# A two-layer decoder trunk: three projection tiles in a row, and three S5 rounds moved behind the weight splits and the ropes

## The chip, the cores and the metric

The kernel runs on one core of one Trainium2 chip. The time is the device time of one execution in microseconds, and the median of several runs is given. The engines are TensorE (PE, with its weight loads as PEld), VectorE (DVE), ScalarE (ACT), GpSimd (POOL) and SyncE (SP), which only issues transfers here.

## What is computed

Two layers, each a set of parallel head groups and a squared-ReLU MLP, over 256 positions of width 1024. Cut to what matters here:

```python
for layer in range(DEPTH):                       # DEPTH = 2
    h = rms_norm(x, ln1_g[layer])
    (a_q, a_ckv, a_kr, i_q, i_k, i_w, b_u, c_q, c_kv, c_gate) = split(h @ w_in[layer])
    a_out = dsa_mixer(...)   # indexer score: sum over 4 heads of relu(iq . ik) * iw, then top 64
    b_out = s5_mixer(b_u, ...)   # 16 groups of 16 channels, 64 complex states each
    c_out = nsa_mixer(...)   # 8 heads; compressed, selected and window branches
    x = x + concat(rms_norm of each) @ w_out[layer]
    x = x + square(relu(rms_norm(x, ln2_g[layer]) @ w_up[layer])) @ w_down[layer]
return rms_norm(x, final_g)

# in s5_mixer: u projected to complex inputs, then a linear recurrence over the positions
xr, xi = einsum('blgh,gph->lbgp', u, bbr), einsum('blgh,gph->lbgp', u, bbi)
h_t = a * h_(t-1) + x_t          # complex, a = mag * exp(i * theta)
y = Re(C h) + d * u
```

## The kernel before

The program is written out by hand, engine by engine, with semaphores between them. Each engine does its instructions in the order in which the code lists them, so that order is all that sets the schedule. The positions lie in two halves of 128 (`t` = 0, 1).

**The input projection.** The weight matrix comes in five column tiles (`TILES`): tile 0 has 512 columns, tile 1 has 308, tiles 2 and 3 have 512 each and tile 4 has 280. A tile comes in four pieces; piece `n` belongs to tile `n // 4`, and pieces go round a ring of four buffers. Each piece is split in two on its way: ACT copies `raw` to `w_hi` (line 725, called `hi(n)` here), DVE computes `w_lo = raw - w_hi` (line 1037, `lo(n)`), and PE then makes three products of the hi and lo parts, 12 matmuls a piece (line 1392). `hi(n)` waits until PE is done with piece `n - 4`. When a tile is whole, ACT moves it from PSUM to `proj` (line 762, `tile_out`) and counts `tile_sb`.

**The S5 rounds.** The 16 groups are done in four rounds. For round `r`, `bu(r)` on PE makes the input products `uT` times `btab` into the PSUM banks `pb[1]` and `pb[2]`; for `r` > 0 it first waits for `bu_read` of the round before, since the banks are the same. `s5_round(r)` on DVE has ten instructions: four products of the table `et` with the two banks (lines 967 and 1093, "the four products"), two additions of SBUF tiles (line 967, `dtmp<-dtmp`, "the two sums") and four scans (line 1103, `scan`). From round 2 on, the scans first wait until POOL is done with the round two before. POOL then does the six instructions of the round's rotation (lines 519 and 662, 128x512 each), and counts `h_made`.

**What else stands on DVE there.** The rotary embeddings ("ropes", lines 967, 1119, 1126, 1146, 1154) of the indexer and group A (needing tile 1), and those of keys and queries of group C (needing tile 4, through `tile_sb` 5, and for the queries also ACT's copy `cqr`, line 791); the normalised latent `cn` (line 1137); the indexer's score (`isc`, lines 971 and 974, `dtmp<-a_zone`, eight instructions); and `cx`, the windows for the compressed branch (line 1177). After it comes the attention loop of 20 units, in which PE's `c_first` (64 rows of `dtmp,w` at line 1392) waits for `cx`.

**PE behind tile 4.** Its queue holds the indexer's transposes, the transposes `qk(0)`, the indexer's scores, then `cn`, `qk(1)`, `qk(2)` and `qk(3)` (transposes of `cqr`; these wait for the query ropes and for the second of ACT's four relus `rel_sb`, line 836, `a_zone<-pb`), the latent's products `ukv,cT`, `qk(4)` and `qk(5)`, and the attention loop. On ACT the relus stand behind `tile_out(4)`, `cqr`, the copies `iqT` and `ikT` (794, 796), eight copies `kvc` (812), a table load and `gate` (833).

Of the kernel before, what the change touches and what calls it, by code (L numbers as in the profile page):

```python
# [22 lines left out]
PART = 128  # L23
# [111 lines left out]
def trunk(nc, x_in, positions, ln1_g, w_in, kv_norm_g, w_uk, w_uv, s5_lambda_re, s5_lambda_im,  # L135
# [4 lines left out]
    with ctx:  # L140
# [557 lines left out]
        def _(act):  # L698
# [40 lines left out]
            for L in range(DEPTH):  # L739
# [61 lines left out]
                def transposed(i):  # L801

                    act.wait_ge(qk_ps.sem, qk_ps.at(L, i + 1))
                    src, what = pb[QK_BANK[i]], QK[i]
                    if what in (0, 1):
                        m = act.activation(cqT[:, 2 * what:2 * what + 2, :].rearrange("p a b -> p (a b)"), src[:],
                                           ACT.Copy)
                    elif what == 2:
                        for kv in range(2):
                            for g in range(2):  # L810
                                for par in range(2):
                                    m = act.activation(
                                        kvc[64 * par:64 * par + 64, kv, g, :],
                                        src[64 * g:64 * g + 64, kv * SEQ + par:(kv + 1) * SEQ:2], ACT.Copy)
                                    if (kv, g, par) != (1, 1, 1):
                                        step(m, False)
                    elif what in (3, 4):
                        m = act.activation(cqrT[:, 2 * (what - 3):2 * (what - 3) + 2, :].rearrange("p a b -> p (a b)"),
                                           src[:], ACT.Copy)
                    elif what == 6:  # L820
                        m = act.activation(aqT.rearrange("p a b -> p (a b)"), src[:], ACT.Copy)
                    else:
                        for g in range(2):
                            dst = kT[:, :, g, :] if what == 5 else akT[:, g::2, :]
                            m = act.activation(dst, src[:].rearrange("p (b n) -> p b n", b=2), ACT.Copy,
                                               scale=mhalf[:, g:g + 1])
                            if g == 0:
                                step(m, False)
                    qk_sb.by(m)
# [8 lines left out]
                cT_sb.by(act.activation(cT[:], pb[3][:, 0:SEQ], ACT.Copy, scale=kvg[:]))  # L838
                for i in range(1, 4):
                    transposed(i)  # L840
                for t in range(TT):
                    act.wait_ge(kv_ps.sem, kv_ps.at(L, t + 1))
                    step(act.activation(ak[:, t, :, ROT:HD], pb[1 + t][:, 0:192].rearrange("p (h n) -> p h n", h=4),
                                        ACT.Copy), False)
                    vsrc = pb[1 + t][:, 192:448].rearrange("p (a b d) -> p b a d", b=2, d=HD)
                    step(act.activation(av[:, t, 0::2, 0:HD], vsrc[:, 0], ACT.Copy), False)
                    kv_sb.by(act.activation(av[:, t, 1::2, HD:PART], vsrc[:, 1], ACT.Copy))
                for i in range(4, 6):
                    transposed(i)
                for br, o in ((0, O_VS), (1, O_VW)):  # L850
                    step(act.activation(vpad[:, :, br, :, 64:128],
                                        proj[:, :, o:o + 128].rearrange("p t (g d) -> p t g d", g=2), ACT.Copy), False)
# [110 lines left out]
        def _(dve):  # L963
# [68 lines left out]
            for L in range(DEPTH):  # L1032
# [95 lines left out]
                dve.wait_ge(roped.sem, roped.at(L, 2))  # L1128
                for n in range(12, 16):
                    lo(n)  # L1130
                s5_round(1)
                for n in range(16, 20):
                    lo(n)
                s5_round(2)
                dve.wait_ge(r_made.sem, r_made.at(L, 2))
                for t in range(TT):
                    m = dve.tensor_scalar(cn[:, t, :], proj[:, t, O_CKV:O_CKV + A_RANK], rkv[:, t:t + 1], None, ALU.mult)
# [15 lines left out]
                A, B = rope(None, heads_of(proj, O_CQ, 8, HD)[:, :, :, 0:ROT], 8, rc, rs, HALF)  # L1153
                roped.by(dve.tensor_tensor(heads_of(cqr, 0, 8, HD)[:, :, :, 0:ROT], A, B, ALU.add))
                dve.wait_ge(roped.sem, roped.at(L, 4))
                s5_round(3)


# [228 lines left out]
        def _(pe):  # L1387
# [12 lines left out]
            for L in range(DEPTH):  # L1400
# [78 lines left out]

                bu(0)  # L1480
                tile(2)
                bu(1)
                tile(3)
                bu(2)
                tile(4)
                bu(3)
                def qk(i, blocks):

                    for b, src in enumerate(blocks):
                        for t in range(TT):  # L1490
                            m = pe.transpose(pb[QK_BANK[i]][:, b * SEQ + t * PART:b * SEQ + (t + 1) * PART],
                                             src[:, t], ident[:])
                    qk_ps.by(m)

                def cols(t, off):
                    return t[:, :, off:off + PART]
# [23 lines left out]
                qk(2, [cols(cqr, 0), cols(cqr, PART)])  # L1520
                qk(3, [cols(cqr, 2 * PART), cols(cqr, 3 * PART)])

                pe.wait_ge(cT_sb.sem, cT_sb.at(L, 1))
                pe.wait_ge(bu_read.sem, bu_read.at(L, ROUNDS))
                for t in range(TT):
                    kv_ps.by(mm(pb[1 + t][:, 0:448], cT[:, t * PART:(t + 1) * PART], ukv[:], True, True))
                pe.wait_ge(rel_sb.sem, rel_sb.at(L, 4))
                qk(4, [cols(proj, O_CQ), cols(proj, O_CQ + PART)])
                qk(5, [cols(proj, O_CQ + 2 * PART), cols(proj, O_CQ + 3 * PART)])
                pe.wait_ge(qk_sb.sem, qk_sb.at(L, 4))  # L1530
                pe.wait_ge(kv_sb.sem, kv_sb.at(L, 2))

# [214 lines left out]
```

## Time and profile before

| | us |
|---|---|
| median of 3 runs | 819.73 |
| lowest, highest | 818.63, 819.82 |
| the profiled execution | 819.89 |
| its span, first to last instruction | 818.1 |

A profile shows one execution. A row of a timeline gives the start and the duration of one instruction, or of several alike in a row (x4), and in brackets the idle time of the engine just before and who ended it. PE rows in single precision count more than once for each matmul of the program: `bu` has four matmuls and shows x8. The granted clock is that of TensorE as a share of 2.4 GHz.

### The profile page before, as it was taken

The numbers are of one execution on the slowest core, as the hardware profiler recorded it, in microseconds if no ns is written. First come the engines' busy times: TensorE is split into PE (matmuls) and PEld (weight loads), VectorE is DVE, ScalarE is ACT, GpSimd is POOL, SyncE is SP. The second block draws the span as 40 slices with busy tenths as digits, with TensorE's granted clock in tenths as the row PEclk, the third lists the DMA queues.
The fourth block names the chain that finished last, engine by engine and source line by source line (L and its number), as shares of the span: only waits on it lengthen the run. The fifth ranks groups of instructions, "written<-read, shape, count | busy, mean of one in ns | idle before, by whom it ended". The sixth has DMA issues, their size and how long they took to land.

```text
span 818.1 us, 11010 instructions
## 1 busy us (share of the span) xinstructions
PE 690.3 (84%) x4016; PEld 607.5 (74%) x4016; DVE 524.9 (64%) x924; ACT 361.6 (44%) x654; POOL 324.3 (40%) x499
## 2 busy tenths in 40 slices
PE   0766384597998999999999967499898999999994
PEld 0665373476888889999987856387687999999983
DVE  4463999768456455577556999948637545555553
ACT  0542044146736355444445526237645444444441
POOL 3289996336415628999400137325510000000000
PEclk9988696689999999999999989679999999999998
DMA  6741230001036985665564423001115666566542
GB/s 170 145 149 57 57 103 0 1 26 48 31 103 129 216 266 183 188 191 187 186 192 121 156 59 101 1 1 52 36 44 180 181 191 194 181 188 193 184 131 78
DMA packets 63208, 100.27 MB, mean 123 GB/s; under 512 B 22577, under 2 KB 27233, under 8 KB 63153
## 3 DMA queue, kind: packets, MB, share of 16 engines
q1 hardware_dynamic: 55696, 97.40, 39.1%
q0 software_dynamic: 1200, 2.01, 2.1%
q10 hardware_dynamic: 6256, 0.15, 0.5%
q8 instruction: 32, 0.52, 0.3%
q14 instruction: 24, 0.19, 0.1%
HBM read 98.49 MB, written 1.05 MB: 122 GB/s over the span
## 4 chain that ended last, share of the span: by engine, by line
PE 57%; DVE 23%; issue 6%; POOL 5%; ACT 4%; DMA 3%; ACTq 2%; DVEq 0%; POOLq 0%
PE pb L1392 57%; DVE dtmp L967 5%; DVE w_lo L1037 4%; DVE scan L1103 2%; DMA raw<-in_w_down 2%; ACTq L383 2%; DVE dtmp L974 1%; DVE x L974 1%; DVE btab L1304 1%; DMA braw<-in_s_b_im 1%; ACT w_hi L725 1%; POOL e L519 1%; POOL bt L519 1%; DVE h_lo L974 1%; DVE top L1188 1%
## 5 line engine op out<-in xcount | busy, mean ns | idle before, releaser
L1037 DVE TENSOR_TENSOR w_lo<-raw,w_hi 128x1024 fp32r<-128x1024 f32 (+2 forms) x176 | 220.3, 1269 | 148.6 <-ACT w_hi L725 148.3
L725 ACT ACTIVATE w_hi<-raw 128x1024 fp32r<-128x1024 f32 (+2 forms) x184 | 188.1, 1027 | 262.2 <-PE pb L1392 242.1
L1392 PE MATMUL pb<-h_hi,w_hi 128*128 128x256 f32 x512 | 145.7, 285 | 3.9 <-DVE w_lo L1037 2.1
L1392 PE MATMUL pb<-h_hi,w_lo 128*128 128x256 f32 x512 | 145.6, 284 | 0.0
L1392 PE MATMUL pb<-h_lo,w_hi 128*128 128x256 f32 x512 | 145.5, 284 | 0.0
L523 POOL TENSOR_SCALAR pst<-stat 128x2 f32<-128x2 f32 (+1 forms) x11 | 2.8, 254 | 307.5 <-ACT proj L729 278.7
L1392 PE MATMUL pb<-w_hi,h_hi 128*128 128x512 f32 (+2 forms) x224 | 86.7, 387 | 25.5 <-DVE w_lo L1037 20.4
L1392 PEld LDWEIGHTS pb<-h_hi,w_hi 128*128 128x128 f32 x512 | 98.9, 193 | 5.2 <-issue 2.5
L1392 PE MATMUL pb<-w_hi,z_hi 128*128 128x512 f32 x256 | 99.8, 390 | 0.0
L1392 PE MATMUL pb<-w_hi,z_lo 128*128 128x512 f32 x256 | 99.8, 390 | 0.0
L1392 PE MATMUL pb<-w_lo,z_hi 128*128 128x512 f32 x256 | 99.6, 389 | 0.0
L1392 PEld LDWEIGHTS pb<-h_hi,w_lo 128*128 128x128 f32 x512 | 99.0, 193 | 0.4
L1392 PEld LDWEIGHTS pb<-h_lo,w_hi 128*128 128x128 f32 x512 | 99.0, 193 | 0.0
L1392 PE MATMUL pb<-w_hi,h_lo 128*128 128x512 f32 (+2 forms) x224 | 84.0, 375 | 0.0
L1392 PE MATMUL pb<-w_lo,h_hi 128*128 128x512 f32 (+2 forms) x224 | 83.9, 374 | 0.0
L677 POOL TENSOR_TENSOR dtmp<-btab,cf 128x128 f32<-128x128 f32 x80 | 41.9, 546 | 78.1 <-DVE cf L1319 55.9
L1392 PEld LDWEIGHTS pb<-w_hi,h_hi 128*128 128x128 f32 x224 | 44.2, 197 | 34.2 <-issue 21.7
L1392 PEld LDWEIGHTS pb<-w_lo,z_hi 128*128 128x128 f32 x256 | 48.1, 188 | 10.1
L1392 PEld LDWEIGHTS pb<-w_hi,z_hi 128*128 128x128 f32 x256 | 48.1, 188 | 9.7
L1392 PEld LDWEIGHTS pb<-w_hi,z_lo 128*128 128x128 f32 x256 | 48.1, 188 | 9.4
L871 ACT ACTIVATE btab<-btab,nmx 128x128 f32<-128x128 f32 x40 | 16.1, 402 | 76.8 <-DVE nmx L1304 76.5
L1392 PEld LDWEIGHTS pb<-w_hi,h_lo 128*128 128x128 f32 x224 | 44.3, 198 | 6.5
(274 smaller groups left out, 1217.6 us busy)
## 6 DMA issues: line engine op xcount, KB each, us to landing
raw<-in_w_up SPq DMA_DIRECT2D x64, 512.0 KB, 4.1
raw<-in_w_down SPq DMA_DIRECT2D x64, 512.0 KB, 4.3
raw<-in_w_in SPq DMA_DIRECT2D x24, 512.0 KB, 4.7
raw<-in_w_out SPq DMA_DIRECT2D x16, 512.0 KB, 3.9
raw<-in_w_in SPq DMA_DIRECT2D x8, 308.0 KB, 3.4
raw<-in_w_in SPq DMA_DIRECT2D x8, 280.0 KB, 3.1
x<-in_x SPq DMA_DIRECT2D x1, 1024.0 KB, 6.6
out<-x SPq DMA_DIRECT2D x2, 512.0 KB, 2.7
```

What stands on the lines that cost most here:

```text
L383: loads.append(queue and queue.dma_start(dst, src).then_inc(s.sem, 16))
L519: step(pool.tensor_tensor(o, a, b, op), wait)
L677: m = pool.tensor_tensor(pn[:, u % 3, a:b], ex[:, u % 3, a:b], cf[:, u % 2, t:t + 1].to_broadcast([PART, b - a]), ALU.mult)
L725: hi_made.by(act.activation(w_hi[:, n % RING, 0:width(n)], raw[:, n % RING, 0:width(n)], ACT.Copy))
L871: step(act.activation(ex[:, i % 3, 0:PART], sc[:, i % 2, 0:PART], ACT.Exp, scale=-1.0, bias=nmx[:, i % 2, 0:1], accum_out=sm[:, i % 3, 0:1 ...
L967: step(dve.tensor_tensor(o, a, b, op), wait)
L974: return dve.scalar_tensor_tensor(out=o, in0=a, scalar=s, in1=b, op0=op0, op1=op1)
L1037: lo_made.by(dve.tensor_tensor(w_lo[:, n % RING, 0:width(n)], raw[:, n % RING, 0:width(n)], w_hi[:, n % RING, 0:width(n)].bitcast(F32), AL ...
L1103: m = dve.tensor_tensor_scan(scan[:, r % 2, i, j * SEQ:(j + 1) * SEQ], mag, dtmp[:, 4 + i, j * SEQ:(j + 1) * SEQ], 0.0, ALU.mult, ALU.add)
L1188: step(dve.max(top8[:, c:c + 8], isc[:, a:b]), False)
L1304: m = dve.tensor_tensor_reduce(sc[:, i % 2, a:b], pb[i % 2][:, a:b], mask[:, a:b], -(HD ** -0.5), 3e38, ALU.add, ALU.min, nmx[:, i % 2, t: ...
L1392: return pe.matmul(o, l, r, start=start, stop=stop, skip_group_check=True)
```

## The change

On PE, tiles 2, 3 and 4 follow each other, where `bu(1)` and `bu(2)` stood between them. `bu(1)` now stands behind tile 4, `bu(2)` behind `qk(3)`, and `bu(3)` behind `qk(5)`, ahead of the latent's products. On DVE, rounds 1 and 2 leave their places ahead of and behind the splits of pieces 16 to 19, and stand in a row with round 3, behind the last rope. On ACT, the copies of `qk(4)` and `qk(5)` come ahead of the latent's copies. POOL and SP keep their order, and no instruction is added or removed. It is the same in both layers.

```diff
@@ block.scalar @@
                 for i in range(1, 4):
                     transposed(i)
+                for i in range(4, 6):
+                    transposed(i)
                 for t in range(TT):
                     act.wait_ge(kv_ps.sem, kv_ps.at(L, t + 1))
...
-                for i in range(4, 6):
-                    transposed(i)
@@ block.vector @@
                 for n in range(12, 16):
                     lo(n)
-                s5_round(1)
                 for n in range(16, 20):
                     lo(n)
-                s5_round(2)
                 dve.wait_ge(r_made.sem, r_made.at(L, 2))
...
                 dve.wait_ge(roped.sem, roped.at(L, 4))
+                s5_round(1)
+                s5_round(2)
                 s5_round(3)
@@ block.tensor @@
                 bu(0)
                 tile(2)
+                tile(3)
+                tile(4)
                 bu(1)
-                tile(3)
-                bu(2)
-                tile(4)
-                bu(3)
...
                 qk(3, [cols(cqr, 2 * PART), cols(cqr, 3 * PART)])
 
+                bu(2)
+                pe.wait_ge(rel_sb.sem, rel_sb.at(L, 4))
+                qk(4, [cols(proj, O_CQ), cols(proj, O_CQ + PART)])
+                qk(5, [cols(proj, O_CQ + 2 * PART), cols(proj, O_CQ + 3 * PART)])
+                bu(3)
                 pe.wait_ge(cT_sb.sem, cT_sb.at(L, 1))
                 pe.wait_ge(bu_read.sem, bu_read.at(L, ROUNDS))
                 for t in range(TT):
                     kv_ps.by(mm(pb[1 + t][:, 0:448], cT[:, t * PART:(t + 1) * PART], ukv[:], True, True))
-                pe.wait_ge(rel_sb.sem, rel_sb.at(L, 4))
-                qk(4, [cols(proj, O_CQ), cols(proj, O_CQ + PART)])
-                qk(5, [cols(proj, O_CQ + 2 * PART), cols(proj, O_CQ + 3 * PART)])
```

On DVE, layer 0, this stood in a row before, from the splits of pieces 12 to 15 to the latent (a scan shows as a scalar-tensor-tensor in these lists):

```order
L1037 TENSOR_TENSOR w_lo<-raw,w_hi 128x1024 x4
L967 TENSOR_TENSOR dtmp<-et,pb 128x512 x3
L1093 TENSOR_TENSOR dtmp<-et,pb 128x512
L967 TENSOR_TENSOR dtmp<-dtmp 128x512 x2
L1103 SCALAR_TENSOR_TENSOR scan<-sp,dtmp 128x256 x4
L1037 TENSOR_TENSOR w_lo<-raw,w_hi 128x560 x4
L967 TENSOR_TENSOR dtmp<-et,pb 128x512 x3
L1093 TENSOR_TENSOR dtmp<-et,pb 128x512
L967 TENSOR_TENSOR dtmp<-dtmp 128x512 x2
L1103 SCALAR_TENSOR_TENSOR scan<-sp,dtmp 128x256 x4
L1137 TENSOR_SCALAR cn<-proj,rkv 128x128 x2
```

And at the same place now, the line numbers being two less from here on:

```order
L1126 TENSOR_TENSOR ak<-dtmp 128x8x16
L1037 TENSOR_TENSOR w_lo<-raw,w_hi 128x1024 x4
L1037 TENSOR_TENSOR w_lo<-raw,w_hi 128x560 x4
L1135 TENSOR_SCALAR cn<-proj,rkv 128x128 x2
L967 TENSOR_TENSOR dtmp<-proj,rc 128x64
```

Nothing stands between the two groups of splits any more; both rounds are behind the last rope, where the four rows of a round now come three times, once for each of rounds 1, 2 and 3.

On PE, layer 0, behind the indexer's scores, before:

```order
L1513 MATMUL pb<-ident,cn 128x128 x2
L1491 MATMUL pb<-ident,proj 128x128 x4
L1491 MATMUL pb<-ident,cqr 128x128 x8
L1392 MATMUL pb<-ukv,cT 128x448 x2
L1491 MATMUL pb<-ident,proj 128x128 x8
L1392 MATMUL pb<-kT,cqrT 128x128
```

And now:

```order
L1511 MATMUL pb<-ident,cn 128x128 x2
L1489 MATMUL pb<-ident,proj 128x128 x4
L1489 MATMUL pb<-ident,cqr 128x128 x8
L1392 MATMUL pb<-uT,btab 128x256 x4
L1489 MATMUL pb<-ident,proj 128x128 x8
L1392 MATMUL pb<-uT,btab 128x256 x4
L1392 MATMUL pb<-ukv,cT 128x448 x2
L1392 MATMUL pb<-kT,cqrT 128x128
```

The inputs of rounds 2 and 3 (`uT,btab`) have moved in behind the query transposes, and the latent's products (`ukv,cT`) behind all of them.

## Rows read from the trace of the kernel before

**Rows 1.** The page: busy time of each engine, and the chain by engine.
```profile
PE 690.3 (84%) x4016; PEld 607.5 (74%) x4016; DVE 524.9 (64%) x924; ACT 361.6 (44%) x654; POOL 324.3 (40%) x499
PE 57%; DVE 23%; issue 6%; POOL 5%; ACT 4%; DMA 3%; ACTq 2%; DVEq 0%; POOLq 0%
```

**Rows 2.** Busy us by stretch: length, PE, PEld, DVE, ACT, POOL; granted clock; DMA.
```profile
74.40:153.50 79.10, 39.99 (x178) 31.28 (x178) 77.83 (x100) 18.80 (x43) 65.70 (x62) 0.76 0.14 42
461.60:529.40 67.80, 46.22 (x221) 37.62 (x219) 66.28 (x101) 23.96 (x49) 34.13 (x26) 0.86 0.22 70
492.00:500.20 8.20, 8.20 (x59) 7.95 (x58) 7.86 (x10) 1.83 (x3) 6.50 (x5) 1.00 0.65 209
500.20:510.00 9.80, 6.31 (x38) 5.11 (x37) 9.63 (x14) 9.34 (x24) 7.70 (x6) 1.00 0.00 1
```

**Rows 3.** Timeline of DVE, layer 1, from the group A rope to the indexer score.
```profile
477.38 0.29 DVE L1126 TENSOR_TENSOR ak<-dtmp 128x128 f32<-128x128 f32 x1
...
482.25 1.88 DVE L967 TENSOR_TENSOR dtmp<-et,pb 128x512 f32<-128x512 f32 x3
...
493.08 1.47 DVE L1037 TENSOR_TENSOR w_lo<-raw,w_hi 128x560 fp32r<-128x560 f32 x1 [0.27 <-ACT w_hi L725]
...
496.97 2.39 DVE L967 TENSOR_TENSOR dtmp<-dtmp 128x512 f32<-128x512 f32 x2
...
504.90 1.17 DVE L1146 TENSOR_TENSOR proj<-dtmp 128x64 f32<-128x64 f32 x1
...
513.79 1.29 DVE L967 TENSOR_TENSOR dtmp<-dtmp 128x512 f32<-128x512 f32 x2
515.12 2.44 DVE L1103 TENSOR_TENSOR_SCAN scan<-sp,dtmp 128x256 f32<-128x256 f32 x4
...
519.30 7.11 DVE L974 SCALAR_TENSOR_TENSOR dtmp<-a_zone,cs,dtmp 128x128 f32<-128x128 f32 x6
```

**Rows 4.** Timeline of PE: layer 0 first, then layer 1.
```profile
76.96 3.78 PE L1392 MATMUL pb<-uT,btab 128*128 128x256 f32 x8 [5.20 <-DVE dtmp L1093]
...
107.09 1.89 PE L1392 MATMUL pb<-uT,btab 128*128 128x256 f32 x8
...
492.11 1.89 PE L1392 MATMUL pb<-uT,btab 128*128 128x256 f32 x8
...
500.01 1.89 PE L1392 MATMUL pb<-uT,btab 128*128 128x256 f32 x8
...
511.30 1.97 PE L1491 MATMUL pb<-ident,cqr 128*128 128x128 f32 x8 [1.70 <-DVE cqr L1154]
...
529.38 7.04 PE L1392 MATMUL pb<-dtmp,w 128*64 128x32 f32 x64 [9.75 <-DVE dtmp L1177]
```

**Rows 5.** Timeline of ACT, layer 1, from the last split to the relus.
```profile
492.37 0.67 ACT L725 ACTIVATE w_hi<-raw 128x560 fp32r<-128x560 f32 x1 [2.05 <-PE pb L1392]
...
500.21 0.88 ACT L762 ACTIVATE proj<-pb,r 128x280 f32<-128x280 f32 x2 [6.01 <-PE pb L1392]
501.12 1.06 ACT L791 ACTIVATE cqr<-proj 128x1024 f32<-128x1024 f32 x1
...
508.01 1.64 ACT L836 ACTIVATE a_zone<-pb 128x384 f32<-128x384 f32 x4
```

**Rows 6.** Timeline of POOL: rotations of round 1 and 3, layer 0; round 3, layer 1.
```profile
116.43 3.46 POOL L519 TENSOR_TENSOR ptmp<-et,scan 128x512 f32<-128x512 f32 x2
...
141.85 2.74 POOL L519 TENSOR_TENSOR ptmp<-et,scan 128x512 f32<-128x512 f32 x2 [7.54 <-DVE scan L1103]
...
517.64 2.75 POOL L519 TENSOR_TENSOR ptmp<-et,scan 128x512 f32<-128x512 f32 x2 [7.54 <-DVE scan L1103]
...
524.55 1.32 POOL L662 TENSOR_TENSOR et<-et,ptmp 128x512 f32<-128x512 f32 x1
```

**Rows 7.** Timeline of DVE, layer 0: sums and scans of round 2.
```profile
116.38 2.38 DVE L967 TENSOR_TENSOR dtmp<-dtmp 128x512 f32<-128x512 f32 x2
118.80 6.46 DVE L1103 TENSOR_TENSOR_SCAN scan<-sp,dtmp 128x256 f32<-128x256 f32 x4
```

## The prediction, written before the changed kernel was run

> **What bounds the kernel now.** The page comes first: PE is the busiest engine and has most of the chain that ended last, but DVE has 23% of it [rows 1], and a share over the whole span says nothing of one stage. So the table by stretches is read next, for the stage that the change touches: from the first round's products to the start of the first compressed product. There DVE is busy for 77.8 of 79.1 us in layer 0 and for 66.3 of 67.8 us in layer 1, while PE is busy for 40.0 and 46.2 us [rows 2]. DVE is the bound, in both layers, and without a gap. The timelines show where this ends: `c_first` on PE stands idle for 9.75 us until DVE's `cx`, and starts at 529.4 [rows 4]. What counts is thus when DVE is done with `cx`. Between the end of round 3 and that start lie 11.8 us of score and windows (517.6 to 529.4, rows 4 and 6), which the change leaves alone. So the question is: when does round 3 end? Before, that is 141.8 in layer 0 and 517.6 in layer 1, where POOL's rotation of round 3 is released [rows 6].
>
> Two things fill DVE's time besides work of its own. First, ACT's `hi` of piece 19 is paced by PE, and starts at 492.4 [rows 5]. Round 1 (from 482.3) lies just in the time in which DVE would wait for pieces 16 to 19; it is left with 0.27 us of idle before the last [rows 3]. Second, DVE slows while POOL works. The two sums take 1.29 us when POOL is idle, and 2.39 us while it rotates [rows 3]; the four scans 2.44 us against 6.46 us [rows 3, 7]. The four products, which read PSUM, take about 2.5 us either way (482.25 and the next row).
>
> **The change, part by part.** No instruction is added, so it is all a matter of what lies beside what. I follow layer 1, then shift the steps to layer 0.
>
> 1. Splits of pieces 12 to 15 and the start of tile 3: nothing ahead of them on DVE or PE moves but `bu(1)`, which lay in a gap of PE. Worth 0.
> 2. Splits of 16 to 19: each now waits for ACT, which waits for PE's piece four earlier. The last still starts at 493.1, as before. The rounds' 6.3 us are gone from ahead of it, but DVE idles in their place: round 1 has lost its cover, and its price falls due later.
> 3. Tile 4 on PE: without `bu(2)` (1.9 us, from 492.1) it starts at 492.1 and takes the 6.4 us of before (the 7.9 us from 492.1 to 500.0 [rows 4] less about 1.5 us of start-to-start time of `bu`). It ends at 498.5, 1.5 us sooner. ACT moves it by 499.4, at 0.88 us [rows 5]. DVE has done `cn` and idles for some 5 us until then: round 2's cover is lost too.
> 4. Ropes of group C: POOL is idle now. Before, they ended at 511.3 [rows 4], with single steps of 1.17 us [rows 3] where one of like kind took 0.29 us with POOL idle [rows 3]. Two small ropes of about 0.75 us and a large one of 1.3 us make 2.9 us (an estimate; 7.9 us if nothing gets faster, as they took before). They end at 502.3. The copy `cqr`, 1.06 us [rows 5], is there by 500.6.
> 5. Round 1: `bu(1)` is done at 500.4, so DVE goes straight on: 2.5 + 1.3 + 2.44 us = 6.3 us, to 508.6.
> 6. **The new wait.** Round 2 needs `bu(2)`, and that stands on PE behind `qk(2)` and `qk(3)`, which wait for ACT's second relu. The relus start 8.0 us after the end of tile 4 (508.0 less 500.0 [rows 4, 5]) and the second is done 0.8 us later; now that is 507.3. The eight transposes take 1.1 us at full clock, and 1.97 us as they ran at half of it [rows 4]; `bu(2)` has 1.9 to 3.8 us [rows 4]. The clock was granted in full for the 9.8 us behind tile 4 [rows 2]. I take 511.0, nearer the full clock, with 510.1 and 512.9 as ends. DVE waits for W = 2.4 us (1.5 to 4.3).
> 7. Round 2 from 511.0, beside POOL's rotation of round 1 (508.6 to some 517.7: 8.2 us alone, from 517.64 to 525.87 [rows 6], and more with DVE in its way, 3.46 for 2.74 us in its first two). Products 2.5 us, sums 2.4 us, one scan of 1.6 us, three of 0.6 us: 8.4 us, to 519.4.
> 8. Round 3 follows at once (`bu(3)` waited for the products of round 2, and was ready 3 us ahead). Beside it POOL rotates round 2, all of it. The products hide in it, the sums take 2.4 us, and of the scans between two and four are slowed: 9.5 to 11.4 us (the latter by rows 7); I take 10.3 us, since POOL has some 9.5 us of work. It ends at 529.7, where it ended at 517.6: **12.1 us later**.
> 9. The score meets the rotation of round 3 as before, 7.1 us for six of its instructions [rows 3], so nothing is won or lost there. The latent's products and copies, now behind `bu(3)`, are done at about 526, and the attention loop starts only after 540: hidden.
>
> Layer 0: tile 3 ends at 107.1 [rows 4], tile 4 at 113.5, ropes at 117.4, round 1 at 123.7, `bu(2)` at 126.1, round 2 at 134.5, and round 3 at 144.8 against 141.8: **3.0 us later**. It costs less here since more was slowed before: the scans of round 2 took 6.46 us [rows 7], and POOL was busy for 65.7 of 79.1 us [rows 2].
>
> The sum is 12.1 + 3.0 = 15.1 us on the profiled execution's 819.89 us, which stands 0.16 us above the median: 834.8 us.
>
> The same in a formula, for the two layers together: the shift is 2W + 4X - 27.1 us, where X is the mean of rounds 2 and 3. The 27.1 us are what lies between the end of round 1 as worked out and the old end of round 3 (9.0 and 18.1 us). With W = 2.4 and X = 9.35 it gives 15.1 us.
>
> **Two rules weighed.** The slowed sums and scans each read two SBUF tiles, and the products, unslowed, read one and a PSUM bank [rows 3, 7]. The Trainium skill (SBUF — State Buffer, "Who interferes with whom") says just this of VectorE and GpSimd: an instruction with two SBUF inputs and a GpSimd one that reads SBUF exclude each other whole. Taken to the letter, the 8.2 us of POOL and the 3.7 us of DVE would add up to about 12 us for round 3, and the sum would be some 3 us larger.
>
> In the stretch of tile 4 the granted clock was 1.00, with `bu(2)` at its head [rows 2, 4]. The Trainium skill (TensorE: Matmul & The Clock Gate, "Loop structure matters more than you think") advises keeping matmuls back to back so that the clock stays up, which speaks for three tiles in a row. By it something would be won where the clock had sunk between them; by the row there is nothing to win there, and the sum takes nothing.
>
> **The rivals.**
> - *POOL does not slow the moved rounds* (8%). If rounds 2 and 3 ran in 6.3 us each, the shift is 4.8 + 25.2 - 27.1 = 2.9 us: 822.6 us. For it: with POOL idle a round did run in 6.3 us (from 511.3 to 517.6). Against it: rows 3 and 7 show the slowing whenever POOL rotates, and a rotation (8.2 us) is longer than a round.
> - *Faster: the freed ropes and splits give back more than the idle costs* (4%). In layer 0 DVE was slowed nearly all along. If neither the wait on `bu(2)` nor POOL held the rounds up, the shift is 25.2 - 27.1 = -1.9 us: 817.8 us. It decides at 2W + 4X = 27.1 us: with X = 6.3 the wait must be under 1 us, and with W = 2.4, X under 5.6 us, less than a round takes alone.
> - *All of rounds 2 and 3 is slowed* (8%). X = 11.4 us gives 4.8 + 45.6 - 27.1 = 23.3 us: 843.0 us.
> - *The later start is met by a warmer PE* (4%). `c_first` takes 7.04 us at half clock behind its gap [rows 4]. Nearer PE work could have it at full clock, 3.5 us less in each layer: 15.1 - 7.0, so 827.8 us. Against it: the idle gap ahead of it stays as long.
> - *It makes no difference* (2%): the stage has slack that I don't see, 819.7 us. Rows 2 speak against it.
>
> **How the numbers follow.** The forecast has 74%; its own ends are 11.7 us (`bu(2)` at full clock, round 3 in 9.5 us) and 20 us (half clock, 11.4 us), so 831.4 to 840 us. For 8 times in 10 I reach down to part of the warmer and unslowed cases and a little above: 826 to 841 us. Over 0.2% (1.6 us, about what can be told from no change here) faster has 4%, within it 3% (the last rival, and a little of the first), slower 93%.
>
> **What would show it.** In the profile after: DVE idles between the splits of pieces 16 to 19 (about 2 us before each) and some 5 us ahead of the ropes; the ropes take about 3 us; DVE waits for PE 1.5 to 4.3 us ahead of round 2's products; round 3's scans are slowed; `c_first` starts 3 us later in layer 0, and 15 us later in layer 1 (12 of its own); behind it all is as before. It is wrong if DVE does not idle ahead of piece 17, or if rounds 2 and 3 take 6.3 us.

## The result, and the profile after

| | before | after |
|---|---|---|
| median, us | 819.18 (4 runs) | 834.06 (4 runs) |
| lowest, highest | 817.25, 819.82 | 831.64, 837.76 |
| the profiled execution | 819.89 | 837.76 |
| its span | 818.1 | 836.0 |

The ratio is 1.0195, with a 95% interval of 1.0174 to 1.0216, which is 14 to 18 us: slower, and by the two medians about 15 us (their quotient is 1.018). Whether it is more than 2% stays open. The profiled execution of after is the slowest of its four, so its 17.9 us of difference hold about 3 us that the medians don't.

The page of the changed kernel, busy time and chain by engine, answers to [rows 1]:

```profile
PE 687.1 (82%) x4016; PEld 605.9 (72%) x4016; DVE 513.9 (61%) x924; ACT 361.1 (43%) x654; POOL 321.8 (38%) x499
PE 60%; DVE 19%; issue 6%; ACT 5%; POOL 4%; DMA 3%; ACTq 2%; DVEq 0%; POOLq 0%
```

DVE does the same 924 instructions in 11.0 us less than before, and yet the kernel is slower. The stretches of the two stages, from the first round's products to `c_first`, say how both can be (columns as in [rows 2]: stretch, length, PE, PEld, DVE, ACT, POOL, granted clock, DMA). The last three are tile 3 in layer 0 with the first matmuls of tile 4, the end of tile 3 and tile 4 in layer 1, and what follows them:

```profile
74.90:158.60 83.70, 36.85 (x178) 29.61 (x178) 69.89 (x100) 18.37 (x43) 64.09 (x62) 0.76 0.14 39
465.70:545.60 79.90, 46.58 (x221) 37.26 (x219) 63.49 (x101) 23.76 (x49) 33.60 (x26) 0.80 0.19 60
95.20:109.50 14.30, 14.24 (x52) 11.58 (x53) 7.57 (x6) 2.16 (x4) 13.80 (x14) 0.78 0.57 156
492.00:502.20 10.20, 10.20 (x68) 9.50 (x67) 2.15 (x5) 2.50 (x4) 0.00 (x0) 1.00 0.53 179
502.20:514.00 11.80, 9.08 (x58) 7.87 (x57) 8.78 (x22) 11.17 (x27) 1.50 (x2) 1.00 0.00 1
```

Before, DVE had 1.3 us of idle time in the first stage and 1.5 us in the second (length less busy time, [rows 2]). Now it has 13.8 and 16.4 us. Idle time has grown by 27.4 us and busy time has shrunk by 10.8 us, so the two stages are 16.6 us longer together. The engine that sets the end does its work faster, and waits more than it gains.

Where the idle time lies is told by the timeline of DVE in layer 1 (start, duration, what; in brackets the idle time just before and who ended it). It answers to [rows 3]:

```profile
488.80 0.74 DVE L1037 TENSOR_TENSOR w_lo<-raw,w_hi 128x560 fp32r<-128x560 f32 x1 [2.33 <-ACT w_hi L725]
...
496.97 0.74 DVE L1037 TENSOR_TENSOR w_lo<-raw,w_hi 128x560 fp32r<-128x560 f32 x1 [1.98 <-ACT w_hi L725]
...
503.29 0.23 DVE L967 TENSOR_TENSOR dtmp<-proj,rc 128x64 f32<-128x64 f32 x1 [5.18 <-ACT proj L762]
...
506.06 1.88 DVE L967 TENSOR_TENSOR dtmp<-et,pb 128x512 f32<-128x512 f32 x3
...
508.58 1.30 DVE L967 TENSOR_TENSOR dtmp<-dtmp 128x512 f32<-128x512 f32 x2
509.91 2.44 DVE L1103 TENSOR_TENSOR_SCAN scan<-sp,dtmp 128x256 f32<-128x256 f32 x4
514.09 1.88 DVE L967 TENSOR_TENSOR dtmp<-et,pb 128x512 f32<-128x512 f32 x3 [1.74 <-issue]
...
516.60 3.38 DVE L967 TENSOR_TENSOR dtmp<-dtmp 128x512 f32<-128x512 f32 x2
520.01 3.38 DVE L1103 TENSOR_TENSOR_SCAN scan<-sp,dtmp 128x256 f32<-128x256 f32 x4
523.43 1.88 DVE L967 TENSOR_TENSOR dtmp<-et,pb 128x512 f32<-128x512 f32 x3
...
528.35 5.43 DVE L1103 TENSOR_TENSOR_SCAN scan<-sp,dtmp 128x256 f32<-128x256 f32 x4
...
535.50 7.11 DVE L974 SCALAR_TENSOR_TENSOR dtmp<-a_zone,cs,dtmp 128x128 f32<-128x128 f32 x6
```

There are three kinds of wait. The four splits of pieces 16 to 19 wait 2.0 to 2.3 us each for ACT (8.3 us together), the ropes wait 5.18 us for tile 4, and round 2 waits 1.74 us. What of this was there before? Of the splits' idle time 0.27 us in [rows 3], since round 1 lay in it. The wait ahead of round 2 is put down to "issue", that is, to nothing that the profile shows. It is the wait for `bu(2)`, as the rows of PE show (layer 0 first, then layer 1; they answer to [rows 4]):

```profile
95.26 0.77 PE L1392 MATMUL pb<-w_hi,h_hi 128*128 128x512 f32 x1 [22.97 <-DVE w_lo L1037]
...
109.10 0.29 PE L1392 MATMUL pb<-w_hi,h_hi 128*128 128x280 f32 x1
...
115.28 1.89 PE L1392 MATMUL pb<-uT,btab 128*128 128x256 f32 x8
...
496.01 0.29 PE L1392 MATMUL pb<-w_hi,h_hi 128*128 128x280 f32 x1
...
502.18 1.89 PE L1392 MATMUL pb<-uT,btab 128*128 128x256 f32 x8
...
511.20 1.06 PE L1489 MATMUL pb<-ident,cqr 128*128 128x128 f32 x8 [1.22 <-ACT a_zone L836]
512.10 1.89 PE L1392 MATMUL pb<-uT,btab 128*128 128x256 f32 x8
...
516.62 1.99 PE L1392 MATMUL pb<-uT,btab 128*128 128x256 f32 x8 [1.75 <-DVE dtmp L1093]
526.06 3.33 PE L1392 MATMUL pb<-ukv,cT 128*128 128x448 f32 x4 [7.44 <-DVE dtmp L1093]
...
545.58 7.04 PE L1392 MATMUL pb<-dtmp,w 128*64 128x32 f32 x64 [12.45 <-DVE dtmp L1177]
```

The rows of 280 columns are the first of tile 4, so tile 3 of layer 0 lasts 13.8 us (95.26 to 109.10), and tile 4 lasts 6.2 us in both layers. `bu(2)` runs from 512.10 to 513.99, behind `qk(2)` and `qk(3)`, which waited 1.22 us for a relu of ACT; round 2 starts at 514.09. `c_first` still stands 12.45 us until `cx`, and takes the 7.04 us of before.

ACT in layer 1, its last split, tile 4's move and the relus, answers to [rows 5]:

```profile
496.26 0.67 ACT L725 ACTIVATE w_hi<-raw 128x560 fp32r<-128x560 f32 x1 [2.05 <-PE pb L1392]
...
502.38 0.88 ACT L762 ACTIVATE proj<-pb,r 128x280 f32<-128x280 f32 x2 [4.29 <-PE pb L1392]
...
510.18 1.64 ACT L836 ACTIVATE a_zone<-pb 128x384 f32<-128x384 f32 x4
```

And POOL in layer 1, the first two instructions of the rotations of rounds 1, 2 and 3, and the last of round 2, answers to [rows 6]:

```profile
512.43 2.63 POOL L519 TENSOR_TENSOR ptmp<-et,scan 128x512 f32<-128x512 f32 x2 [32.09 <-DVE scan L1103]
...
523.47 2.62 POOL L519 TENSOR_TENSOR ptmp<-et,scan 128x512 f32<-128x512 f32 x2 [2.38 <-DVE scan L1103]
...
531.13 1.53 POOL L662 TENSOR_TENSOR et<-et,ptmp 128x512 f32<-128x512 f32 x1
533.86 2.73 POOL L519 TENSOR_TENSOR ptmp<-et,scan 128x512 f32<-128x512 f32 x2 [1.21 <-DVE scan L1103]
```

POOL had nothing to do for 32.09 us, through the splits and the ropes that it used to slow, and then works side by side with rounds 2 and 3. Round 1, with POOL idle, takes 6.3 us; round 2 takes 9.3 us (514.09 to 523.43) and round 3 10.4 us (to 533.82).

Layer 0 is the same picture. Its DVE rows stand beside [rows 7]; the ropes start at 116.39, 3.51 us behind `cn`:

```profile
101.52 0.89 DVE L1037 TENSOR_TENSOR w_lo<-raw,w_hi 128x560 fp32r<-128x560 f32 x1 [1.62 <-ACT w_hi L725]
...
116.39 0.23 DVE L967 TENSOR_TENSOR dtmp<-proj,rc 128x64 f32<-128x64 f32 x1 [3.51 <-ACT proj L762]
...
127.18 1.88 DVE L967 TENSOR_TENSOR dtmp<-et,pb 128x512 f32<-128x512 f32 x3 [1.75 <-issue]
...
141.42 5.43 DVE L1103 TENSOR_TENSOR_SCAN scan<-sp,dtmp 128x256 f32<-128x256 f32 x4
```

The account in the profiled executions: the stage of layer 1 is 12.1 us longer and that of layer 0 is 4.5 us longer, 16.6 us together. The other 1.3 us of the 17.9 lie outside the two stages.

### The profile page after: what moved, and what is told of

It is laid out like the page before. It is cut to its first block, busy times and chain, and to the rows that moved or that the text cites. A ratio compares the mean times of both kernels' runs of the same rounds, so it can differ in the third digit from the quotient of the medians.

```text
span 836.0 us, 11006 instructions
## 1 busy us (share of the span) xinstructions
PE 687.1 (82%) x4016; PEld 605.9 (72%) x4016; DVE 513.9 (61%) x924; ACT 361.1 (43%) x654; POOL 321.8 (38%) x499
## 4 chain that ended last, share of the span: by engine, by line
PE 60%; DVE 19%; issue 6%; ACT 5%; POOL 4%; DMA 3%; ACTq 2%; DVEq 0%; POOLq 0%
PE pb L1392 59%; DVE dtmp L967 4%; DVE scan L1103 3%; DVE w_lo L1037 3%; DMA raw<-in_w_down 2%; ACTq L383 2%; DMA braw<-in_s_b_im 1%; DVE dtmp L974 1%; DVE x L974 1%; DVE btab L1304 1%; ACT w_hi L725 1%; POOL e L519 1%; POOL bt L519 1%; DVE h_lo L974 1%; DVE top L1188 1%
## 5 line engine op out<-in xcount | busy, mean ns | idle before, releaser
L1037 DVE TENSOR_TENSOR w_lo<-raw,w_hi 128x1024 fp32r<-128x1024 f32 (+2 forms) x176 | 214.9, 1236 | 162.3 <-ACT w_hi L725 162.1
L1392 PE MATMUL pb<-w_hi,h_hi 128*128 128x512 f32 (+2 forms) x224 | 86.7, 387 | 34.9 <-DVE w_lo L1037 31.1
L1392 PEld LDWEIGHTS pb<-w_lo,h_hi 128*128 128x128 f32 x224 | 44.3, 198 | 7.2
```

Of the source, the lines that this page charges most:

```text
L1037: lo_made.by(dve.tensor_tensor(w_lo[:, n % RING, 0:width(n)], raw[:, n % RING, 0:width(n)], w_hi[:, n % RING, 0:width(n)].bitcast(F32), AL ...
L1392: return pe.matmul(o, l, r, start=start, stop=stop, skip_group_check=True)
```

## The experiments

The theory: the 6.3 us of round 1 stood in time in which DVE waits anyway, and moving it uncovers that time; moving round 2 costs little by itself; what is given back is POOL's slowing of DVE. The rivals, case by case, are in the expectations. "Tile 3" and the other names are those of the code.

One table first, for all runs. The stages are measured from the first round's products to `c_first`, both layers added, from the view by stretches of each kernel's one profile. Idle is their length less DVE's busy time.

| kernel | median, us | ratio (95%) | both stages | DVE busy | DVE idle |
|---|---|---|---|---|---|
| before | 819.18 | 1 | 147.0 | 144.2 | 2.8 |
| after | 834.06 | 1.0195 (1.0174 to 1.0216) | 163.6 | 133.4 | 30.2 |
| e1_bu2_early | 832.73 | 1.0179 (1.0156 to 1.0203) | 161.3 | 135.0 | 26.3 |
| e9_bu1_in_place | 833.58 | 1.0201 (1.0168 to 1.0235) | 162.0 | 132.6 | 29.4 |
| e2_round1_back | 820.85 | 1.0031 (1.0016 to 1.0046) | 148.9 | 139.3 | 9.6 |
| e3_round1_back_bu3_early | 819.57 | 1.0012 (0.9993 to 1.0030) | 148.3 | 141.4 | 6.9 |
| e6_qk45_alone | 817.98 | 1.0005 (0.9994 to 1.0016) | 147.0 | 144.4 | 2.6 |
| e4_after_no_rotation | 812.24 | 0.9939 (0.9921 to 0.9956) | 142.4 | 111.3 | 31.1 |
| e5_before_no_rotation | 785.28 | 0.9607 (0.9592 to 0.9622) | 116.0 | 112.0 | 4.0 |
| e11_after_a_ropes_later | 823.34 | 1.0069 (1.0050 to 1.0087) | 152.7 | 139.5 | 13.2 |
| e7_round1_back_cx_first | 807.66 | 0.9893 (0.9852 to 0.9933) | 137.5 | | |
| e8_before_cx_first | 806.38 | 0.9863 (0.9841 to 0.9884) | 135.6 | | |
| e10_best_guess | 807.89 | 0.9872 (0.9854 to 0.9891) | 137.0 | | |

Each ratio is against before on the same chip in the same rounds (818.56 us for e1, e9, e2 and e3; 817.52 for e4 to e7; 818.52 for e8, e10 and e11). In the last three rows the score is no longer ahead of `c_first`, so busy time isn't comparable.

### e1_bu2_early: the wait for `bu(2)` taken away

```diff
                 qk(1, [cols(proj, O_KS), cols(proj, O_KW)])
+                bu(2)
...
                 qk(3, [cols(cqr, 2 * PART), cols(cqr, 3 * PART)])
-                bu(2)
```

> The changed kernel, with bu(2) on PE moved from behind qk(3) to behind qk(1), so ahead of the wait for ACT's second relu. Theory (DVE's end decides, and the wait for bu(2), 1.75 us in each layer, is one term of it): the wait ahead of round 2's products is gone, but POOL's rotation of round 1 keeps its place, so that one more scan is slowed; round 3 ends 0.7 us sooner in each layer, about 1.4 us in all, 832.6 us. Rival (the wait is a full term): 3.5 us less, 830.5 us. Rival (the wait is covered by POOL's slowing alone): no change, 834 us.

Measured: 832.73 us, 1.0179. DVE in layer 1, round 2:

```profile
509.90 1.88 DVE L967 TENSOR_TENSOR dtmp<-et,pb 128x512 f32<-128x512 f32 x3
...
512.42 2.39 DVE L967 TENSOR_TENSOR dtmp<-dtmp 128x512 f32<-128x512 f32 x2
514.85 5.42 DVE L1103 TENSOR_TENSOR_SCAN scan<-sp,dtmp 128x256 f32<-128x256 f32 x4
```

The wait is gone, as the missing bracket shows, and with it goes the doubt about the row that was put down to "issue". But the scans now take 5.42 us where they took 3.38, since round 2 has moved up into POOL's rotation of round 1. Of the 1.74 us only some 0.7 us are won in a layer: round 2 and its wait took 11.1 us (512.35 to 523.43), and now take 10.4. The medians lie 1.3 us apart, as the theory had it (832.6 us), but that is no more than the intervals are wide. The rival at 830.5 us lies below the interval; the one at 834 us lies within it, and falls by the trace alone. The wait is a small term.

### e9_bu1_in_place: `bu(1)` back in PE's gap

```diff
                 tile(2)
+                bu(1)
                 tile(3)
                 tile(4)
-                bu(1)
```

> The changed kernel, with bu(1) on PE alone put back ahead of tile 3; DVE, ACT and POOL as in the changed kernel. In layer 0 of the changed kernel tile 3 took 14.3 us where it took 12.4 us before, 5.6 us of it at half clock against 2.7 us, after 23 us of idle PE that bu(1) had split before. Theory (bu(1) in the gap brings the clock up sooner): tile 3 of layer 0 takes 12.4 us again, nothing else moves, 1.9 us less: 832.2 us. Rival (how long the half clock lasts varies by itself from run to run): tile 3 takes between 12.4 and 14.3 us with or without bu(1), and the median stays at 834 us.

Measured: 833.58 us, 1.0201 (1.0168 to 1.0235). The interval (832.3 to 837.8 us) begins at the theory's 832.2 us and holds the rival's 834 us, so the median hardly tells them apart. The trace tells a little more. PE, layer 0, where tile 3 starts:

```profile
77.70 3.78 PE L1392 MATMUL pb<-uT,btab 128*128 128x256 f32 x8 [5.20 <-DVE dtmp L1093]
...
95.49 0.77 PE L1392 MATMUL pb<-w_hi,h_hi 128*128 128x512 f32 x1 [14.01 <-DVE w_lo L1037]
```

The gap of 22.97 us ahead of tile 3 is back to 14.01 us, and the stage of layer 0 is 82.3 instead of 83.7 us long. This is taken up under what was not expected.

### e2_round1_back and e3_round1_back_bu3_early: only round 2 moved

e2, on PE and on DVE, in which the inputs of rounds 1 and 2 are back ahead of where they are needed:

```diff
@@ block.vector @@
                 for n in range(12, 16):
                     lo(n)
+                s5_round(1)
                 for n in range(16, 20):
                     lo(n)
...
-                s5_round(1)
                 s5_round(2)
                 s5_round(3)
@@ block.tensor @@
                 tile(2)
+                bu(1)
                 tile(3)
                 tile(4)
-                bu(1)
+                bu(2)
...
                 qk(3, [cols(cqr, 2 * PART), cols(cqr, 3 * PART)])
-                bu(2)
```

e3 is e2 with `bu(3)` moved up from behind `qk(5)` to behind `qk(1)`.

> The changed kernel with round 1 alone put back: bu(1) ahead of tile 3, round 1 on DVE ahead of the splits of pieces 16 to 19, bu(2) right behind tile 4; rounds 2 and 3 stay behind the ropes. Theory (what was lost is mostly the cover of round 1, which fitted the time in which DVE waits for the pieces): round 3 ends 2.8 us later than before the change in layer 1 (ropes end at 502.3, round 2 at 508.6, a wait of 4.3 us for bu(3), and a round 3 half slowed) and 0.5 us sooner in layer 0: 821.5 us. Rival (what costs is that rounds stand behind the ropes at all and meet POOL's rotations): two of three rounds are still there, so some 10 of the 15 us stay: 829 us.

> As the kernel with round 1 put back, and bu(3) on PE moved from behind qk(5) to behind qk(1). Theory: the wait for bu(3) is gone in layer 1, but round 3 then has POOL's rotation of round 2 beside it in full (10.3 us): 518.9 against 517.6 in layer 1, 0.5 us sooner in layer 0, 820.0 us, the same as before the change within its noise. Rival (slowing by POOL is what was lost): rounds 2 and 3 in a row keep it, 824 us or more.

Measured: 820.85 us, 1.0031 (1.0016 to 1.0046), and 819.57 us, 1.0012 (0.9993 to 1.0030). The two stages of e2:

```profile
75.30:154.90 79.60, 38.93 (x179) 30.34 (x179) 76.94 (x100) 18.24 (x43) 65.19 (x62) 0.76 0.14 41
463.20:532.50 69.30, 44.68 (x220) 36.05 (x219) 62.38 (x101) 23.64 (x49) 34.20 (x26) 0.87 0.21 69
```

And its DVE in layer 1:

```profile
490.10 6.00 DVE L1037 TENSOR_TENSOR w_lo<-raw,w_hi 128x560 fp32r<-128x560 f32 x4
...
512.27 1.88 DVE L967 TENSOR_TENSOR dtmp<-et,pb 128x512 f32<-128x512 f32 x3 [2.61 <-issue]
```

With round 1 back, the four splits stand in one row without idle time. They take 6.00 us instead of four times 0.74, because POOL's rotation of round 1 runs beside them again; yet the stages are 14.7 us shorter than in the changed kernel. So nearly all of the loss goes with round 1: 1.0195 less 1.0031 is 1.6% of 818.56 us, 13.4 us. Some 1 to 2 us of that belong to the wait for `bu(2)`, since e2 also has `bu(2)` right behind tile 4 (e1 took the same wait away for 1.3 us). Moving round 2 costs the other 2.5 us, part of which is the wait that `bu(3)` causes behind `qk(5)` (2.61 us); e3 takes that wait away and is at a time that can't be told from before.

### e6_qk45_alone: the part that should do nothing

```diff
@@ block.tensor @@
+                pe.wait_ge(rel_sb.sem, rel_sb.at(L, 4))
+                qk(4, [cols(proj, O_CQ), cols(proj, O_CQ + PART)])
+                qk(5, [cols(proj, O_CQ + 2 * PART), cols(proj, O_CQ + 3 * PART)])
                 pe.wait_ge(cT_sb.sem, cT_sb.at(L, 1))
                 pe.wait_ge(bu_read.sem, bu_read.at(L, ROUNDS))
                 for t in range(TT):
                     kv_ps.by(mm(pb[1 + t][:, 0:448], cT[:, t * PART:(t + 1) * PART], ukv[:], True, True))
-                pe.wait_ge(rel_sb.sem, rel_sb.at(L, 4))
-                qk(4, [cols(proj, O_CQ), cols(proj, O_CQ + PART)])
-                qk(5, [cols(proj, O_CQ + 2 * PART), cols(proj, O_CQ + 3 * PART)])
```

This is the kernel before, with the copies of `qk(4)` and `qk(5)` on ACT moved up too, as in the change.

> The kernel before the change with only the part on the query transposes: qk(4) and qk(5) ahead of the latent's products on PE, and their copies ahead of the latent's on ACT. Theory: both are done some 10 us before DVE's cx releases c_first; no change, 818.6 us. Rival (the copies' order reaches the attention loop): over 1 us either way.

Measured: 817.98 us, 1.0005 (0.9994 to 1.0016), and stages of 147.0 us, as before. The order of the transposes and the latent's products is worth nothing here: `c_first` waits for `cx` all the same.

### e4_after_no_rotation and e5_before_no_rotation: both kernels without three of POOL's rotations

In both, the rotations of rounds 0, 1 and 2 are cut to one small instruction, which leaves the S5 output of those rounds unrotated; POOL's other work and the rotation of round 3 stay:

```diff
+                    if r < ROUNDS - 1:
+                        h_made.by(pool.tensor_tensor(ptmp[:, 0, 0:8], es[:, 0:8], gi[:, 0:8], ALU.mult))
+                        pool.wait_ge(h_made.sem, h_made.at(L, r + 1))
+                        continue
```

> The changed kernel with POOL's rotations of rounds 0 to 2 left out in both layers (six 128x512 instructions each, one of eight elements stands in; the S5 output is then not the reference's); round 3's rotation stays. Theory: rounds 2 and 3 run in 6.3 us each instead of 9.3 and 10.4 us, the wait for bu(2) of 1.7 us stays: 7.1 us less in each layer, 820 us. Rival (DVE's slowing is not from POOL): rounds 2 and 3 keep 9 to 10 us, 834 us.

> The kernel before the change, with the same rotations of rounds 0 to 2 left out. Theory (two effects of opposite sign: the lost cover costs two rounds, and the change pays part of it back since the ropes and in layer 0 the splits and round 2 are no longer slowed by POOL): 16 us less in layer 0 and 7.3 us less in layer 1, 795 us, so that without rotations the change costs 25 us instead of 15. Rival (the rounds in a row lose by being slowed by POOL): without rotations the two orders are equal, so this kernel is within 3 us of the changed one without rotations, 817 to 823 us.

Measured: 812.24 us for the changed kernel (0.9939) and 785.28 us for the one before (0.9607). The two stages of e4:

```profile
75.10:151.00 75.90, 37.37 (x179) 29.94 (x179) 61.03 (x100) 18.66 (x44) 39.77 (x47) 0.73 0.14 43
456.80:523.30 66.50, 46.31 (x220) 36.97 (x218) 50.27 (x101) 23.74 (x49) 9.40 (x11) 0.84 0.23 72
```

And of e5:

```profile
74.50:138.20 63.70, 36.63 (x179) 30.04 (x179) 61.90 (x100) 18.02 (x43) 40.51 (x47) 0.78 0.16 52
443.70:496.00 52.30, 41.52 (x221) 34.66 (x220) 50.11 (x101) 23.42 (x49) 9.90 (x11) 0.97 0.27 91
```

This is the run that splits the loss. Without those rotations DVE is busy for 111.3 and 112.0 us, nearly the same in both orders, and the changed order idles 27.1 us more (31.1 against 4.0). So the uncovered time, with the new wait for `bu(2)` in it (1.74 us in each layer), is worth 27 us, and the two medians lie 27.0 us apart; 25 was expected. With the rotations in, the kernels lie 14.9 us apart, since the changed order then saves 10.8 us of DVE's slowing. 27.1 less 10.8 is 16.3 us, against the 16.6 us of the stages.

Both absolute times were missed: the kernels came out 8 and 10 us faster than expected. The trace of e4 shows the larger part of it: in layer 1 the ropes of the indexer and group A, between the scans of round 0 and piece 12, take 3.7 us (463.1 to 466.8), where they take 9.7 us beside POOL's rotation of round 0 (472.1 to 481.8 in the changed kernel). These 6 us were in neither expectation. The rest isn't accounted for.

### e11_after_a_ropes_later: other work as cover

In the changed kernel, DVE's ropes of the indexer and of group A are moved from ahead of the splits of pieces 12 to 15 to behind them, so that they, and no longer nothing, lie in the wait for pieces 16 to 19:

```diff
                 s5_round(0)
 
+                for n in range(12, 16):
+                    lo(n)
                 dve.wait_ge(tile_sb.sem, tile_sb.at(L, 2))
...
                 dve.wait_ge(roped.sem, roped.at(L, 2))
-                for n in range(12, 16):
-                    lo(n)
                 for n in range(16, 20):
                     lo(n)
```

> The changed kernel with the ropes of the indexer and of group A on DVE (some 10 us in both layers) moved from ahead of the splits of pieces 12 to 15 to behind them, so that tile 3 starts sooner and the ropes lie where DVE idles between the splits of 16 to 19. Theory (the change costs by idle time of DVE that nothing fills): tile 3 and all behind it come some 9 us sooner in each layer, less a few us since the splits and ropes still meet POOL; 816 to 820 us, most of the loss given back with the rounds left where the change put them. Rival (the loss is in rounds 1 to 3 in a row behind the ropes): the rounds are still there, so 830 us or more.

Measured: 823.34 us, 1.0069 (1.0050 to 1.0087), above the range of the theory and far below the rival. DVE in layer 1:

```profile
466.95 7.95 DVE L1037 TENSOR_TENSOR w_lo<-raw,w_hi 128x1024 fp32r<-128x1024 f32 x4
...
489.90 0.23 DVE L967 TENSOR_TENSOR dtmp<-proj,rc 128x64 f32<-128x64 f32 x1 [5.17 <-ACT proj L762]
```

The splits of pieces 16 to 19 no longer wait at all in layer 1 (four in 2.70 us from 481.64), though the ropes of group C still wait for tile 4. By the table the idle time falls by 17.0 us, and busy time grows by 6.1. Net 10.9 us in the stages, 10.3 us by the two ratios. The growth is all in layer 0 (76.03 for 69.89 us), where the ropes of group C now stand beside POOL's rotation of round 0 and take 8.0 us (107.93 to 115.88) instead of 2.8. In layer 1 it comes out even (63.50 and 63.49 us): the splits of pieces 12 to 15, which took 4.63 us, now meet that rotation and take 7.95 us, and the ropes, which stood beside it, come behind most of it and take 6.8 us for 9.7. The cover is what counts, whatever work it is made of; and what is moved under it changes its own neighbour on POOL too.

### e8_before_cx_first, e7_round1_back_cx_first and e10_best_guess: a version that beats both

`c_first` waits for `cx`, and the score stands ahead of it on DVE though nothing on PE's way to `c_first` needs it. e8 is the kernel before with the two swapped; e7 is the same swap in e3; e10 is e7 with the ropes moved as in e11.

```diff
-                for h in range(I_HEADS):
-                    dve.wait_ge(rel_sb.sem, rel_sb.at(L, h + 1))
...
-                tt(isc, isc, cmask[:], ALU.add)
...
                 dve.wait_ge(qk_sb.sem, qk_sb.at(L, 1))
...
+                for h in range(I_HEADS):
+                    dve.wait_ge(rel_sb.sem, rel_sb.at(L, h + 1))
...
+                tt(isc, isc, cmask[:], ALU.add)
```

> The kernel before the change with only the windows cx moved ahead of the indexer's score on DVE. Theory (c_first waits for cx alone): as in the kernel with round 1 back, where this edit took 819.6 us to 807.7 us; 11 to 12 us less, 806 us. Rival (it needs the rounds behind the ropes): less than half of that, 812 us or more.

> The kernel with round 1 back and bu(3) early, and on DVE the windows cx ahead of the indexer's score. Theory (c_first waits for DVE alone, and behind its start DVE idles for 4.3 us in each layer while PE makes the compressed products): the eight score instructions then lie beside c_first's 7 us, DVE's idle 4.3 us go, 8.6 us less: 811 us. Rival (something else than cx holds c_first or the units behind it): under 3 us less, 817 us or more.

> Round 1 back, bu(3) early, cx ahead of the score, and the ropes of the indexer and of group A behind the splits of pieces 12 to 15. Theory: DVE still has 4 us of idle ahead of the group C ropes in this order, and tile 3 waits for DVE's ropes; with them moved tile 3 starts some 9 us sooner and round 3 ends 7 us sooner in layer 1 and 3 us sooner in layer 0: 798 us. Rival (DVE is busy throughout, so an order gains nothing): 807.7 us, as without the ropes moved.

Measured: 806.38 us (0.9863), 807.66 us (0.9893) and 807.89 us (0.9872). DVE of e8 in layer 1:

```profile
510.26 5.80 DVE L1165 TENSOR_TENSOR dtmp<-kvc,posT 128x120 f32<-128x120 f32 x7
...
517.65 3.20 DVE L974 SCALAR_TENSOR_TENSOR dtmp<-a_zone,cs,dtmp 128x128 f32<-128x128 f32 x6
```

By the ratios, swapping wins 11.2 us in the kernel before (e8, as expected) and 9.7 us in the other order (e7 against e3; by the medians 11.9 us, and the stages are 10.8 us shorter). e7 was expected at 811 us: the direction held, and it won more than the 8.6 us of its theory. It does not win the whole score (about 9.5 us a layer), since whichever of the two comes first meets POOL's rotation of round 3: seven windows take 5.80 us instead of the 2.00 us that they take at 543.52 in the changed kernel, while the six steps of the score fall from 7.11 to 3.20 us. e8 is 1.4% faster than the kernel before and 3.3% faster than the changed one.

e10 was expected at 798 us, and its rival, no gain, held. Its stages are 137.0 us long against 137.5 in e7: in layer 1 the splits of pieces 12 to 15 take 7.92 us beside POOL, and those of 16 to 19 take 5.96 us. The moved ropes fill next to none of the waits that are left (DVE idles for 6.9 us in these stages, against 7.1 in e7); they only change places under POOL with the splits.

## Why the prediction was right, and where it was off

The time, 834.06 us against 834.8, came out by the mechanism that was written down. That the two lie within 1 us is in part luck: in the profiled executions the stages lengthened by 16.6 us and the whole by 17.9 us, where 15.1 had been written down. Step by step:

- **What bounds the stage.** Right. In all kernels with the score in its place `c_first` waited for `cx`, and the length of the two stages moved with the medians: 16.6 and 14.9 us (after), 5.7 and 4.8 us (e11), 1.9 and 2.3 us (e2).
- **Step 1, "Worth 0".** Right in layer 1. In layer 0 it missed a term: tile 3 took 13.8 us where it took 12.4 before (94.7 to 107.1), since more of its matmuls ran at the lower clock (1.2 GHz): the granted clock was 0.78 on average in the 14.3 us from 95.2, behind an idle gap of 22.97 us, and 0.88 in the 12.4 us of before, where `bu(1)` lay in the gap. Whether the gap was the reason stays open (see the last section). It ended at 109.1 instead of 107.1; 0.5 us of that is an earlier shift of the whole layer.
- **Step 2, uncovered splits.** Right: 8.3 and 7.3 us of idle time where there had been next to none. By e2 and the pair e4, e5 this is nearly the change's whole weight.
- **Step 3, tile 4.** It took 6.2 us in both layers, for 6.4; DVE then idled 5.18 and 3.51 us for the "some 5 us".
- **Steps 4 and 5.** Right: the ropes took 2.8 us for 2.9, round 1 took 6.3 us.
- **Step 6, the wait.** Mis-sized: W = 2.4 us, measured 1.74 and 1.75, inside 1.5 to 4.3. The granted clock was 1.00 up to 514.0, so that `bu(2)` and the transposes ran at the short end of their bounds.
- **Step 7, round 2.** Mis-sized: 8.4 us, measured 9.3. The scans were right (3.4 us), the two sums took 3.38 us where 2.4 was taken from [rows 3]. In e1, where they stand 1.7 us earlier against the rotation, the same two sums take 2.39 us. The 8.2 us of POOL that this step calls "alone" were not: that rotation ran beside the score [rows 3, 6], and no run here shows a rotation with no such work beside it.
- **Step 8, round 3.** 10.3 us, measured 10.4.
- **Step 9.** Right: the score took 7.11 us again, and the latent's products were done long ahead of `c_first`.

In layer 1 the misses cancel: ropes and round 1 come 0.4 us sooner than written (against the start of piece 12's split), the wait is 0.7 us shorter, round 2 is 0.9 us longer and round 3 0.1 us longer: 12.1 us predicted, 12.1 measured. In layer 0 they don't: 3.0 us predicted, 4.5 measured, and the difference is tile 3 (1.5 us), less 0.2 us for tile 4, less 0.7 us of wait, plus 0.9 us of round 2. By the formula, with W = 1.74 and X = 9.86, the shift is 15.8 us, and the stages have 16.6. One sum of the prediction is off: its upper end, with W = 4.3 us and rounds of 8.4 and 11.4 us, is 21.1 us by the formula and not 20; the measured W and X lie well below it.

The rivals: *POOL does not slow the moved rounds* falls by the scans of 5.43 us, and by e4, in which each moved round takes 6.3 us without the rotation. *Faster* falls by the same X. *All of rounds 2 and 3 is slowed* would need X = 11.4. *A warmer PE* falls by the row of `c_first`, 7.04 us before and after, at a granted clock of 0.50 both times. *No difference* falls by the ratio.

Of the rules that were weighed, the one on a port shared by VectorE and GpSimd gave 3 us more if taken to the letter, about 12 us for round 3. Round 3 took 10.4 us. Its sums and scans took 7.8 us (2.37 and 5.43) for 3.7 alone, while POOL needed 9.2 us (523.47 to 532.66) for a rotation that takes 8.2 beside the score: they hold each other up, but the whole sum of their times does not come out. By the Trainium skill (SBUF — State Buffer, "Who interferes with whom"), one waits while the other has the port. The trace agrees on which instructions do it, since the products, with one SBUF input, stay at 2.5 us in every round; it does not bear out the adding up of whole rounds and rotations. The clock was full through tile 4 in both layers, before and after, so three tiles in a row had nothing to win there.

## What to carry to other kernels

Before moving work on the engine that bounds a stage, look at what it would be doing otherwise in that place: work that stands in a wait which another engine sets is free there, and costs nearly its full time anywhere else (27 us here for two rounds in two layers and the new wait, by e4 and e5). Add to it the second account, of what slows beside what: the same move took 11 us of slowing off DVE, and putting round 1 back or moving the ropes brought 6 us of it back (e2, e11). And look at what the waiting engine really waits for: swapping two neighbours on DVE so that `cx` came ahead of the score won 11 us over the kernel before, where no placing of the rounds that was tried won anything.

## What was not expected

**The start of tile 3 in layer 0.** PE rows of 0.6 us and more, instead of 0.39 us, stand at the start of tile 3: 14 in the changed kernel and 6 in the one before. With `bu(1)` back in the gap (e9) there are 6 again, also in e2, e3 and e6, which all have it there; e1 and e4, without it, have 9 each. That looked like a use of `bu(1)` beyond its own work. But e5, e7 and e8 have `bu(1)` in the gap too, and show 11, 11 and 12. So the number varies by as much among kernels with it as between them and those without, and what sets it stays open; it was worth some 1.5 us in layer 0 of the profiled execution.

**How much the slowing depends on the meeting.** The same two sums of DVE take 1.29 us with POOL idle, and 2.37 us (round 3 of the changed kernel), 2.50 us (round 3 of e2) or 3.38 us (round 2 of the changed kernel) beside a rotation; four scans take 2.44, 3.38, 5.43 or 6.46 us [rows 7]; the four splits of 560 columns take 2.70 us in e11 and 6.00 us in e2. POOL mostly pays less: the first two instructions of its rotations take 2.6 to 2.9 us beside most rounds, the score and the windows, but 3.46 us beside round 2 in layer 0 of the kernel before [rows 6], 3.60 us beside the splits of e2, and 4.58 us beside the wider splits of pieces 12 to 15 in e11. Which of POOL's instructions a given one meets changes it by a microsecond, so a size taken from one meeting is not good for the next. That is the 0.9 us of step 7.
